# Score matmuls of the sliding-window heads taken in turn from the two halves of the contraction rows, with the mask's two matmuls behind all of them

## The chip, the cores and the metric

The kernel runs on the 8 NeuronCores of one Trainium2 chip, and every core runs the same program on its own 128 of the 1024 tokens (with the tokens before them that it needs). The time is the device time in microseconds (us) of the slowest core, lower is better. The numbers of the trace are those of core 3, the slowest one of the profiled execution.

## What is computed

One layer of a hybrid block. A combined projection feeds a Mamba-2 group of heads and a group of sliding-window attention heads; both are projected out and added to the input, and a gated convolutional feed-forward layer follows. All data are f32. The change is in the attention scores alone:

```python
def band_attention_with_sinks(q, k, v, sinks):
    ...
    qb = q.reshape(b, nc, CHUNK, hkv, grp, d)
    scores = jnp.einsum('bcqkgd,bcskd->bkgcqs', qb, kb).astype(jnp.float32) * (HEAD_DIM ** -0.5)
    key_chunk = jnp.arange(nc)[:, None] - (WINDOW_CHUNKS - 1) + jnp.arange(WINDOW)[None, :] // CHUNK
    valid = (key_chunk >= 0)[None, None, None, :, None, :]
    scores = jnp.where(valid, scores, -jnp.inf)
    ...
    pexp = jnp.exp(scores - m)
    denom = jnp.sum(pexp, axis=-1, keepdims=True) + jnp.exp(sk - m)
    probs = (pexp / denom).astype(v.dtype)
    out = jnp.einsum('bkgcqs,bcskd->bcqkgd', probs, vb)
```

There are 16 query heads and 4 key/value heads of 64 dimensions, chunks of 64 tokens, and a window of two chunks (128 keys).

## The kernel before

The order of the work on each engine is written out by hand, one program for each engine, with semaphores between them. TensorE's program opens with the projections of k, v, C and q, and then goes through ten blocks `b` of the convolved B and x columns. A block is two halves (`block_half`, L1354): each is 24 matmuls of 128x512 into one PSUM bank (three passes over eight slices of the contraction). Between and behind the halves stand small pieces of the scan (`state` L1379, `scan_out` L1403 to L1405, `turn_block` L1365, `repeat_decays` L1390) and of the attention. After the blocks come the late projections, the two output projections (all L1183), and the feed-forward layer: gate (L1183), value (L1461) and down (L1490). The feed-forward weights and those of the output projections come in through SyncE's DMA queue (`raw<-w`, L377) into 18 slots; ScalarE copies the high part of a split weight (L426) and VectorE makes the low part (L738).

The attention has three parts `a`. Part 0 holds the halo tokens and is small; parts 1 and 2 are the core's two chunks of queries, with 128 keys each. For each part:

- `scores(a)` on TensorE stands between the two halves of block 4, 6 or 8. A head has 64 dimensions, so a score matmul contracts over 64 of the 128 rows: `qT` and `kT` hold the heads of one half `s` = 0 in partitions 0 to 63, and those of `s` = 1 in partitions 64 to 127. Parts 1 and 2 have eight such matmuls (L1273), each for a pair of query heads of one key head: 128 queries by 128 keys in f32, which the trace shows as two weight loads (PEld) and two matmul records each. The result of number `n = 4 * s + 2 * m + i` goes to `marks[:, n, :]`: numbers 0 to 3 (the half `s` = 0) lie in one PSUM bank, and 4 to 7 in the next.
- In part 1 a core may have a chunk before its first that doesn't exist. `key_mask` holds -1e28 or 0, and a matmul with the rows of `ones_r` adds it to the first 64 keys of four heads at once (L1275, fp32r, all 128 rows, 256 columns), one for each bank.
- `s_mm` is raised by the last of these. VectorE takes the maxima (`tops`, L849 to L852), ScalarE the exponentials (L471), VectorE scales them (`probs`), TensorE turns them in the next block (`turn_probs` L1281), ScalarE copies them out of PSUM (L477), and TensorE multiplies them by v (`values` L1296).

Of the kernel before, what the change touches and what calls it, by code (L numbers as in the profile page):

```python
# [23 lines left out]
P = 128  # L24
# [8 lines left out]
Q_H, KV_H, HD, CHUNK = 16, 4, 64, 64  # L33
# [117 lines left out]
def over(ap, n):  # L151

    return ap.unsqueeze(1).to_broadcast([ap.shape[0], n, ap.shape[1]])
# [22 lines left out]
def build():  # L176
# [26 lines left out]
    qT, kT, vt, xn = (own[n] for n in ("qT", "kT", "vt", "x_ext_sb"))  # L203
# [83 lines left out]
    marks = flat(pa[:, 2:, :]).rearrange("p (n c) -> p n c", c=P)  # L287
# [12 lines left out]
    part_at = [0, 8 * QPAD, 8 * QPAD + 8 * CHUNK]  # L300
# [62 lines left out]
    with ctx, nc.Block() as block:  # L363
# [809 lines left out]
        def _(pe):  # L1173
            mm, turn = nc.tensor.matmul, nc.tensor.transpose
# [82 lines left out]
            def scores(a):  # L1257
                if a == 0:
                    pe.wait_ge(q_done, 3)
                    pe.wait_ge(acs_done, 1)  # L1260
                else:
                    pe.wait_ge(aT_done, a)
                for s in range(2):
                    rows = slice(s * HD, (s + 1) * HD)
                    for m in range(2):
                        if a == 0:
                            j = 2 * m + s
                            ins = mm(marks[32 * j:32 * j + 32, 0, :], qT[rows, 32 * m:32 * m + 32], kT[rows, m, 0:P], start=True, stop=True)
                            continue
                        for i in range(2):  # L1270
                            n = 4 * s + 2 * m + i
                            qs, ks = part_at[a] + (2 * m + i) * P, a * CHUNK
                            ins = mm(marks[:, n, :], qT[rows, qs:qs + P], kT[rows, m, ks:ks + P], start=a == 2 or n % 4 == 0, stop=a == 2)  # L1273
                    if a == 1:
                        ins = mm(marks[:, 4 * s:4 * s + 4, 0:CHUNK], ones_r[:, :], over(key_mask[:, :], 4), start=False, stop=True)  # L1275
                ins.then_inc(s_mm, 1)

# [235 lines left out]
            for b in range(2 + NK):  # L1513
# [13 lines left out]
                if b in (4, 6, 8):  # L1527
                    scores((b - 4) // 2)
# [159 lines left out]
```

## Time and profile before

| | us |
|---|---|
| median of 3 runs | 391.58 |
| lowest and highest of these | 371.33, 391.79 |
| profiled execution, its own time | 369.6 |
| span of the profiled execution, core 3 | 368.0 |
| spans of the other cores in it | 366.0 to 368.0 |

A span goes from the first to the last instruction of the core; the other 1.6 us of the profiled execution lie around it. PE is TensorE's matmuls, PEld its weight loads, DVE is VectorE, ACT ScalarE, POOL GpSimd and SP SyncE. L12 is line 12 of the kernel before.

### The profile page before, as it was taken

The page shows a single profiled execution, that of the slowest core. Times are in us where ns is not written, and L with a number is a line of the kernel's source. Part 1 is how long each engine was busy: PE and PEld are TensorE (multiplying, and loading weights), DVE is VectorE, ACT ScalarE, POOL GpSimd, SP SyncE. Part 2 cuts the span into 40 slices and gives each one's busy share as a digit, 9 for nine tenths or more (in the row PEclk, how much of TensorE's full clock was granted, in tenths as well). Part 3 has the DMA queues.
Part 4 walks back from the last instruction along what each step waited for, and adds up shares of the span by engine and source line. Part 5 has one row for each costly group of instructions (what it writes and reads, how often), then busy time and mean ns, then how long its engine had stood idle before and what let it go on. Part 6 is the DMA issues. An engine that isn't in the chain of part 4 may idle for free.

```text
span 368.0 us, 7153 instructions; the slowest of 8 cores (366.0 to 368.0 us)
## 1 busy us (share of the span) xinstructions
PE 357.8 (97%) x2305; PEld 309.6 (84%) x2305; DVE 255.0 (69%) x459; ACT 191.6 (52%) x325; POOL 45.2 (12%) x55
## 2 busy tenths in 40 slices
PE   6899999999999999999999999999999999999995
PEld 5798978888887878887888999999888888889983
DVE  1789698887947957495766743147557888788785
ACT  2356472534443543485254363427657666666653
POOL 1000035000027302030302020303000000000000
PEclk9999999999999999999999999999999999999999
DMA  6999995101101010101100899999999999999001
GB/s 156 279 322 339 327 333 185 58 2 57 59 0 43 17 60 0 58 3 58 59 0 2 242 305 345 331 354 323 289 308 282 295 324 322 339 330 331 35 1 59
DMA packets 18452, 66.51 MB, mean 181 GB/s; under 512 B 2224, under 2 KB 2608, under 8 KB 18032
## 3 DMA queue, kind: packets, MB, share of 16 engines
q1 hardware_dynamic: 18272, 66.05, 55.2%
q8 instruction: 20, 0.33, 0.4%
q14 instruction: 16, 0.13, 0.1%
q10 hardware_dynamic: 144, 0.00, 0.0%
HBM read 65.31 MB, written 0.52 MB: 179 GB/s over the span
## 4 chain that ended last, share of the span: by engine, by line
PE 77%; DMA 7%; ACT 6%; issue 4%; DVE 3%; DVEq 0%; SPq 0%; ACTq 0%; POOLq 0%
PE ps_proj L1354 31%; PE ps_proj L1183 20%; PE ps_proj L1461 7%; PE ps_attn L1490 5%; DMA raw<-w 5%; ACT w_hi L426 4%; PE ps_turn L1379 3%; DMA x_first<-x 3%; PE ps_turn L1365 2%; DVE w_lo L738 1%; PE ps_attn L1403 1%; PE ps_proj L1273 1%; PE ps_proj L1296 1%; PE ps_attn L1405 1%; PE ps_proj L1281 1%
## 5 line engine op out<-in xcount | busy, mean ns | idle before, releaser
L1354 PE MATMUL ps_proj<-hT,w_hi 128*128 128x512 f32 x320 | 79.7, 401 | 0.0
L738 DVE TENSOR_TENSOR w_lo<-raw,w_hi 128x1024 fp32r<-128x1024 f32 x54 | 66.4, 1229 | 8.5 <-ACT w_hi L426 5.8
L1354 PEld LDWEIGHTS ps_proj<-hT,w_hi 128*128 128x128 f32 x320 | 58.9, 189 | 13.6 <-issue 0.6
L426 ACT ACTIVATE w_hi<-raw 128x1024 fp32r<-128x1024 f32 x54 | 56.5, 1045 | 3.7 <-DMA raw<-w 3.5
L1183 PEld LDWEIGHTS ps_proj<-h,raw 128*128 128x128 f32 x352 | 42.5, 190 | 1.9 <-issue 0.3
L1183 PE MATMUL ps_proj<-h,raw 128*128 128x130 f32 x352 | 43.0, 275 | 0.1
L921 DVE SCALAR_TENSOR_TENSOR conv<-pre,vec_sb,conv 128x1024 f32<-128x1024 f32 x30 | 40.6, 1352 | 3.2 <-ACT conv L488 1.0
L1354 PE MATMUL ps_proj<-hT,w_lo 128*128 128x512 f32 x160 | 40.7, 396 | 0.0
L1354 PEld LDWEIGHTS ps_proj<-hT,w_lo 128*128 128x128 f32 x160 | 30.1, 188 | 7.3
L1183 PE MATMUL ps_proj<-x_sb,raw 128*128 128x136 f32 (+2 forms) x224 | 33.7, 309 | 2.3 <-DVE x_sb L746 2.0
L1183 PEld LDWEIGHTS ps_proj<-x_sb,raw 128*128 128x128 f32 x224 | 30.8, 190 | 5.5 <-issue 3.9
L1490 PE MATMUL ps_attn<-w_hi,hid 128*128 128x512 f32 x88 | 27.9, 403 | 0.0
L916 DVE TENSOR_TENSOR pre<-ps_proj,rs_x 128x512 f32<-128x512 f32 x20 | 13.7, 686 | 20.0 <-PE ps_proj L1354 19.8
L488 ACT ACTIVATE conv<-pre,vec_sb 128x1024 f32<-128x1024 f32 x10 | 12.4, 1242 | 27.5 <-DVE pre L916 24.8
L1461 PE MATMUL ps_proj<-w_hi,h2s 128*128 128x512 f32 (+1 forms) x96 | 25.5, 391 | 0.5 <-ACT w_hi L426 0.5
L1003 DVE SCALAR_TENSOR_TENSOR cv<-gate,vec_sb,cv 128x128 f32<-128x128 f32 x44 | 15.5, 351 | 11.2 <-ACT cv L517 8.4
L517 ACT ACTIVATE cv<-gate,vec_sb 128x128 f32<-128x128 f32 x22 | 10.8, 492 | 17.2 <-DVE gate L997 17.2
L1490 PEld LDWEIGHTS ps_attn<-w_hi,hid 128*128 128x128 f32 x88 | 15.8, 188 | 3.2
L1461 PEld LDWEIGHTS ps_proj<-w_hi,h2s 128*128 128x128 f32 x96 | 15.9, 189 | 2.9 <-issue 0.6
L681 POOL TENSOR_TENSOR Ce<-Ce,CT 128x260 f32<-128x260 f32 x8 | 8.7, 1085 | 73.3 <-ACT Ce L502 73.3
L1183 PE MATMUL ps_proj<-zy,raw 128*128 128x130 f32 x128 | 15.2, 276 | 0.0
L1183 PEld LDWEIGHTS ps_proj<-zy,raw 128*128 128x128 f32 x128 | 14.6, 190 | 0.3 <-issue 0.3
(228 smaller groups left out, 546.1 us busy)
## 6 DMA issues: line engine op xcount, KB each, us to landing
raw<-w SPq DMA_DIRECT2D x114, 512.0 KB, 8.0
x_sb<-x SPq DMA_DIRECT2D x3, 1024.0 KB, 17.0
x_first<-x SPq DMA_DIRECT2D x2, 512.0 KB, 7.9
x_own<-x_ext SPq DMA_DIRECT2D x1, 520.0 KB, 5.9
out<-o SPq DMA_DIRECT2D x2, 256.0 KB, 2.2
cst_sb<-cst SPq DMA_DIRECT2D x1, 395.0 KB, 14.0
vec_sb<-vec SPq DMA_DIRECT2D x1, 145.0 KB, 10.3
qswap<-qraw SPq DMA_DIRECT2D x4, 34.0 KB
```

The lines of the kernel that those rows point to most:

```text
L426: nc.scalar.activation(w_hi[buf(n)][:, :], raw[slot(SPLIT[n])][:, :], ACT.Copy).then_inc(w_hi_done, 1)
L488: nc.scalar.activation(conv[b % 2][:, :], pre[:, SSM_CONV - 1:], ACT.Identity, bias=one("conv_b", b), scale=tap(b, SSM_CONV - 1)).then_inc ...
L517: nc.scalar.activation(cv[f % 2][:, :], gate_sb[f % 2][:, HALO:], ACT.Identity, bias=one("ffn_b", f), scale=one("ffn_w", f * FFN_CONV + 2) ...
L738: nc.vector.tensor_tensor(w_lo[buf(n)][:, :], raw[slot(SPLIT[n])][:, :], w_hi[buf(n)][:, :].bitcast(F32), ALU.subtract).then_inc(w_lo_done, 1)
L916: nc.vector.tensor_tensor(pre[:, SSM_CONV - 1 + cols.start:SSM_CONV - 1 + cols.stop], pa[:, n, :], rs_x[:, cols], ALU.mult).then_inc(pre_d ...
L921: ins = nc.vector.scalar_tensor_tensor(conv[b % 2][:, :], pre[:, j:j + L], tap(b, j), conv[b % 2][:, :], ALU.mult, ALU.add)
L1003: ins = nc.vector.scalar_tensor_tensor(cv[f % 2][:, :], gate_sb[f % 2][:, j:j + OWN], one("ffn_w", f * FFN_CONV + j), cv[f % 2][:, :], ALU ...
L1183: ins = mm(ps, raw[s][:, k * P:(k + 1) * P], tokens(k), start=k == 0, stop=k == NK - 1)
L1354: ins = mm(pa[:, n, :], weights[wt][:, k * P:(k + 1) * P], hT[:, k, part_, n * 512:(n + 1) * 512], start=k == 0 and wt == "hi" and part_ = ...
L1379: ins = mm(pt[:, 0, 0:STATE], bt[:, t, g, :], xall[j % 2][:, t, :], start=t == 0, stop=t == PRE_T - 1)
L1461: ins = mm(pa[:, 2 + g % 2, 0:width], h2s[:, k, part_, :], w[:, j * width:(j + 1) * width], start=i == 0 and wt == "hi" and part_ == 0 and ...
L1490: ins = mm(pu[:, o_, :], hid[f % DOWN_LAG][:, tok], w[buf(n_)][:, o_ * 512:(o_ + 1) * 512], start=f == 0 and n == 0, stop=last and n == 2)
```

## The change

In parts 1 and 2 the loop over the halves `s` becomes the innermost one: a matmul on rows 0 to 63 is followed by one on rows 64 to 127, and so on. Numbers, operands, destinations and start and stop flags of each matmul stay as they were. The two mask matmuls of part 1 leave the loop over the halves and stand behind all eight. Part 0 keeps its order, in a branch of its own.

```diff
-                for s in range(2):
-                    rows = slice(s * HD, (s + 1) * HD)
-                    for m in range(2):
-                        if a == 0:
+                halves = [(s, slice(s * HD, (s + 1) * HD)) for s in range(2)]
+                if a == 0:
+                    for s, rows in halves:
+                        for m in range(2):
                             j = 2 * m + s
                             ins = mm(marks[32 * j:32 * j + 32, 0, :], qT[rows, 32 * m:32 * m + 32], kT[rows, m, 0:P], start=True, stop=True)
-                            continue
+                else:
+                    for m in range(2):
                         for i in range(2):
-                            n = 4 * s + 2 * m + i
-                            qs, ks = part_at[a] + (2 * m + i) * P, a * CHUNK
-                            ins = mm(marks[:, n, :], qT[rows, qs:qs + P], kT[rows, m, ks:ks + P], start=a == 2 or n % 4 == 0, stop=a == 2)
-                    if a == 1:
+                            for s, rows in halves:
+                                n = 4 * s + 2 * m + i
+                                qs, ks = part_at[a] + (2 * m + i) * P, a * CHUNK
+                                ins = mm(marks[:, n, :], qT[rows, qs:qs + P], kT[rows, m, ks:ks + P], start=a == 2 or n % 4 == 0, stop=a == 2)
+                if a == 1:
+                    for s in range(2):
                         ins = mm(marks[:, 4 * s:4 * s + 4, 0:CHUNK], ones_r[:, :], over(key_mask[:, :], 4), start=False, stop=True)
                 ins.then_inc(s_mm, 1)
```

TensorE's order in block 6, where part 1 stands, before: the state of the scan (L1379), the scores (L1273) with the masks (L1275), and the second half of the block (L1354).

```order
L1379 MATMUL ps_turn<-xall,bt 128x128 x6
L1273 MATMUL ps_proj<-kT,qT 128x128 x4
L1275 MATMUL ps_proj<-key_mask,ones_r 128x4x64
L1273 MATMUL ps_proj<-kT,qT 128x128 x4
L1275 MATMUL ps_proj<-key_mask,ones_r 128x4x64
L1354 MATMUL ps_proj<-hT,w_hi 128x512 x16
L1354 MATMUL ps_proj<-hT,w_lo 128x512 x8
```

The same place after the change; the lines of the kernel are two or three further on (L1382 is the state, L1275 the scores, L1278 the masks, L1357 the block).

```order
L1382 MATMUL ps_turn<-xall,bt 128x128 x6
L1275 MATMUL ps_proj<-kT,qT 128x128 x8
L1278 MATMUL ps_proj<-key_mask,ones_r 128x4x64 x2
L1357 MATMUL ps_proj<-hT,w_hi 128x512 x16
L1357 MATMUL ps_proj<-hT,w_lo 128x512 x8
```

The mask that stood between the two fours has moved behind the second four. In block 8, where part 2 stands, and has no mask, these rows read alike before and after (eight score matmuls in a row); which half each of the eight contracts over is what changes there. The other engines' orders are the same in both.

## Rows read from the trace of the kernel before

**Rows 1.** The page: span, two engines, and the chain by engine.
```profile
span 368.0 us, 7153 instructions; the slowest of 8 cores (366.0 to 368.0 us)
...
PE 357.8 (97%) x2305; PEld 309.6 (84%) x2305; DVE 255.0 (69%) x459; ACT 191.6 (52%) x325; POOL 45.2 (12%) x55
...
PE 77%; DMA 7%; ACT 6%; issue 4%; DVE 3%; DVEq 0%; SPq 0%; ACTq 0%; POOLq 0%
```

**Rows 2.** The chain in order of time: start us, us, what.
```profile
143.59 1.08 PE ps_proj L1273 x8
144.99 1.09 PE ps_proj L1273 x8
...
178.91 1.64 PE ps_proj L1273 x16
```

**Rows 3.** Timeline of PE, part 1: start us, us, engine, line, operation, tiles, xrecords.
```profile
142.08 1.50 PE L1379 MATMUL ps_turn<-xall,bt 128*128 128x128 f32 x12
143.52 1.16 PE L1273 MATMUL ps_proj<-kT,qT 64*128 64x128 f32 x8
144.60 0.39 PE L1275 MATMUL ps_proj<-key_mask,ones_r 128*128 128x256 f32 x1
144.92 1.16 PE L1273 MATMUL ps_proj<-kT,qT 64*128 64x128 f32 x8
146.00 0.39 PE L1275 MATMUL ps_proj<-key_mask,ones_r 128*128 128x256 f32 x1
146.23 3.92 PE L1354 MATMUL ps_proj<-hT,w_hi 128*128 128x512 f32 x16
```

**Rows 4.** Timeline of PE and PEld, part 2.
```profile
178.84 1.71 PE L1273 MATMUL ps_proj<-kT,qT 64*128 64x128 f32 x16
...
180.48 3.58 PEld L1354 LDWEIGHTS ps_proj<-hT,w_hi 128*128 128x128 f32 x16
180.48 3.78 PE L1354 MATMUL ps_proj<-hT,w_hi 128*128 128x512 f32 x15
```

**Rows 5.** Line L1273's matmul records: ns min/median/max, first and last start us.
```profile
L1273 PE MATMUL ps_proj<-kT,qT x32: 272/272/373, 143.5 to 180.3; 64*128 64x128 f32 x32
```

**Rows 6.** Timeline of PE in three instants of part 2: records running at 179.2, 179.6, 180.2.
```profile
178.84 0.60 PE L1273 MATMUL ps_proj<-kT,qT 64*128 64x128 f32 x3
...
179.39 0.49 PE L1273 MATMUL ps_proj<-kT,qT 64*128 64x128 f32 x5
...
179.95 0.49 PE L1273 MATMUL ps_proj<-kT,qT 64*128 64x128 f32 x3
```

**Rows 7.** Timeline of DVE, ACT and POOL around the two parts; in brackets idle time before, releaser.
```profile
146.91 0.68 DVE L916 TENSOR_TENSOR pre<-ps_proj,rs_x 128x512 f32<-128x512 f32 x1
147.23 1.06 ACT L493 ACTIVATE conv<-conv 128x1024 f32<-128x1024 f32 x1
148.52 0.62 POOL L690 TENSOR_SCALAR xd<-conv,vec_sb 128x130 f32<-128x130 f32 x1 [5.14 <-ACT conv L493]
152.12 0.69 DVE L916 TENSOR_TENSOR pre<-ps_proj,rs_x 128x512 f32<-128x512 f32 x1 [4.53 <-PE ps_proj L1354]
153.29 1.24 ACT L488 ACTIVATE conv<-pre,vec_sb 128x1024 f32<-128x1024 f32 x1 [5.00 <-DVE pre L916]
...
186.48 0.69 DVE L916 TENSOR_TENSOR pre<-ps_proj,rs_x 128x512 f32<-128x512 f32 x1 [5.02 <-PE ps_proj L1354]
187.38 1.24 ACT L488 ACTIVATE conv<-pre,vec_sb 128x1024 f32<-128x1024 f32 x1 [5.22 <-DVE pre L916]
```

**Rows 8.** Waits of PE from 143 to 206 us: us in total, times, longest.
```profile
PE ps_proj L1296 <- ACT probT L477: 0.5, 2, 0.3
```

**Rows 9.** Waits of SyncE's DMA queue: us in total, times, longest.
```profile
SPq L369 <- PE ps_proj L1354: 19.9, 1, 19.9
```

**Rows 10.** Timeline of SyncE's queue at the end of the blocks.
```profile
201.24 0.33 SPq L370 DMA_DIRECT2D x_own<-x_ext  x1
201.66 13.54 SPq L377 DMA_DIRECT2D raw<-w  x14
```

**Rows 11.** One stretch: us, busy PE PEld DVE ACT POOL, PEclk, DMA share, GB/s.
```profile
201.60:341.00 139.40, 137.81 (x1008) 125.69 (x1005) 89.71 (x180) 81.22 (x147) 9.79 (x17) 1.00 0.98 310
```

## The prediction, made before the changed kernel ran

> **What bounds the kernel now.** I read the page first: PE is busy 97% of the 368.0 us span and carries 77% of the chain that ended last [rows 1]. Then the chain in order of time, to see whether the score matmuls lie on it: both groups of part 1 (1.08 and 1.09 us) and the one group of part 2 (1.64 us) are pieces of it [rows 2]. Then the timeline of PE around each part, where the reader is to look at the starts, since the records overlap: an instruction costs the step to the next start, not its duration. Last the other engines in the same stretches, to see whether one of them would hold PE up if PE came earlier.
>
> In part 1 PE starts the first four score matmuls (eight records) at 143.52, the first mask at 144.60, the second four at 144.92, the second mask at 146.00, and the block's next half at 146.23 [rows 3]. So a group of eight records costs 1.08 us, the first mask 0.32, the second 0.23, and the whole 2.71 us. In part 2 sixteen records start at 178.84 and the block's half follows at 180.48: 1.64 us [rows 4], where two groups of 1.08 would be 2.16. This is the row on which the forecast rests: without any mask between them the two groups have already overlapped by 0.52 us.
>
> How they overlap is seen in three instants of part 2 [rows 6]. Near its end (179.95 on) three records fill 0.49 us; with 0.272 us for a record [rows 5] they start (0.49 - 0.272) / 2 = 0.11 us apart. That is the pace of one half alone. At the start it is the same after a first step that is longer: three records fill 0.60 us, so the last starts 0.33 after the first, a first step of 0.22 and a step of 0.11. But at 179.6 five records stand in the same 0.49 us: two streams, each at 0.11 us a step. At the place where the half changes, the first records of rows 64 to 127 run beside the last of rows 0 to 63, and neither is slowed. It ends there because the program before then has nothing left for the first half.
>
> **The change part by part.** No instruction is added or taken away: 32 score records, two masks, no DMA, no wait, and the other engines' order stays.
>
> Part 2, alternation alone. Each half has eight records, 0.22 + 6 x 0.11 = 0.88 us from its first to its last start, and 0.20 more until the full-height instruction behind starts (143.52 to 144.60 is that sum, 1.08 [rows 3]). If both halves run side by side all the way, sixteen records cost what eight cost now: 178.84 + 1.08 = 179.92 instead of 180.48. That saves 0.56 us. Bounds: at the least the halves run one behind the other without any overlap, 0.88 x 2 + 0.20 = 1.96 us, which loses 0.32; at the most they overlap wholly, 0.56. I take the upper end, since the five records in 0.49 us [rows 6] are that overlap, shown on these very instructions, and the row without it is that of part 1, where a mask keeps the halves apart.
>
> Sixteen records of two halves fill 1.71 us in part 2 [rows 4], and in strict program order they would fill 0.88 + 0.88 + 0.27 = 2.03 us, the ninth not starting before the eighth. The page "TensorE: Matmul & The Clock Gate" of the Trainium skill, section "Part 3: Packing small matmuls — row/col tiling", says that matmuls do start and end strictly in program order, and that only weight loads are pulled ahead; the trace doesn't agree. By the rows the sum below is 367.8 us, by the page 368.2 (the rival of program order).
>
> Part 1, alternation and masks. The sixteen records again take 1.08 us, so the first mask starts at 144.60, as it does now, with all eight heads behind it. Then the two masks: the one in front of a full-height instruction cost 0.23 us (146.00 to 146.23 [rows 3]). The second follows a full-height one with its load ahead, and its 256 columns are half of a block matmul's 512, whose step is (3.92 - 0.40) / 15 = 0.235 us, where 0.40 is one record's duration and 16 records fill 3.92 [rows 3]: 0.12 us. So the block's half starts at 144.60 + 0.23 + 0.12 = 144.95 instead of 146.23, which saves 1.28 us. Of it, 0.32 - 0.12 = 0.20 is the way back from the mask to a half-height group and out again that is now made once, and 1.08 the second group that lies beside the first. Bounds: without overlap 1.96 + 0.35 = 2.31 us, which saves 0.40; with it 1.28. I take 1.28, by the same row.
>
> What it does to the rest. PE comes to block 6's second half 1.28 us earlier and to block 8's 1.84 us earlier. Would something be late there? After part 1 DVE, ACT and POOL finish what they hold by 147.59, 148.29 and 149.14 and then stand idle until PE's half ends: DVE 4.53 us, and ACT 5.00 behind DVE [rows 7]. After part 2 the same places show 5.02 and 5.22 us [rows 7]. The idle time shrinks to some 3.2 and 4.5 us and still covers it; the cover would be gone only beyond a gain of 4.5 us. Everything behind, the maxima and exponentials too, is released by PE and moves with it. The only wait of PE on another engine between 143 and 206 us is 0.5 us in two places, from the turned probabilities to their copy [rows 8]; both ends of it move together, so it stays.
>
> After the blocks the weights come in. SyncE's queue waits 19.9 us for PE's last block [rows 9], issues `x_own` at 201.24 and the weights from 201.66 on [rows 10]; from there to 341 us the DMA share is 0.98 and PE is busy 137.8 of 139.4 us [rows 11]. The two are so near to each other that a gain on PE alone would be lost to the DMA. But the stream's start hangs on PE's last block and moves by the same 1.84 us, so stream and PE keep their places to each other, to the end.
>
> Sum: 0.56 + 1.28 = 1.84 us, 0.5% of the profiled execution's 369.6 us: 367.8 us. The three runs shown have a median of 391.58 and a lowest of 371.33; two of them are some 20 us longer than the profiled one, which nothing in its rows explains, and the sum stands against the profiled one. Against the lowest run it would be 369.5.
>
> **The rivals.**
> *Alternation overlaps no more than the order before did.* PE would have to reach ahead for only as far as it did at 179.4, with the records of one head (two) on the same half in the way. For it: one place of overlap was seen, not a whole stretch. Against it: there several records of one half lay ahead of the first of the other, in an alternating order only two. Price: part 2 keeps its 1.64 us; part 1 becomes 1.64 + 0.35 = 1.99 instead of 2.71 and saves 0.72. Time: 368.9 us.
> *Matmuls start in program order.* A head is two records, one behind the other on its half, so a head's second record would hold up the other half's first. The first head of each half then pays its first step alone: 0.22 us more in each part, 0.44 in all. For it: no row shows alternating heads. Against it: 1.71 us instead of 2.03 [rows 4]. Time: 368.2 us. It is the rule of the page named above.
> *The gain is made on PE and given back.* The stream of weights would have to take as long from 201 us on as it can and end at 341 whatever PE does. For it: the DMA share of 0.98 [rows 11]. Against it: the queue's wait of 19.9 us on PE [rows 9] shows who starts it. Price: all of 1.84. Time: 369.6 us, no change.
> *Slower: each change of half costs like a change of height.* The step from a half-height group to a full-height instruction is 0.20 us instead of 0.11, and the first step inside a new group 0.22 [rows 3, 6]. If an alternating order paid both at each of the eight heads, a part would cost 8 x 0.42 = 3.4 us: part 2 loses 1.7, part 1 (3.4 + 0.35 against 2.71) loses 1.0. Time: 372.3 us. It decides from the point at which a change of half costs over 0.2 us. Against it stands the change of half that is in the trace, which cost less than nothing (1.64 for 2.16). The Trainium skill's page "TensorEngine Tiling (Array Packing)", section "Key Properties", has it that only a change of the tiling mode drains the array, not a change of tile within it; the 1.64 us agree.
>
> **How the numbers follow.** Whole overlap, kept to the end: 0.64, at 367.8. Program order: 0.07, at 368.2. No more overlap than before: 0.14, at 368.9. Given back: 0.11, at 369.6. Slower: 0.04, at 372.3. The likeliest gives the forecast, 367.8. The unknown costs reach from a saving of 0.08 (no overlap in either part, 0.40 - 0.32) to 1.84. To this comes the difference between executions: the spans of the cores differ by 2.0 us [rows 1], and the lowest run by 1.7 from the profiled one. So the range goes from 366.2 (1.6 under the forecast) to 371.2 (369.5, with the smallest saving, and 1.7 more). A measurement of this kernel can tell about 2%, 7.4 us, from no change, and no case reaches that: within 2% 0.95; faster by over 2% 0.03 and slower 0.02 are left for what I haven't seen.
>
> **What would show it right or wrong.** In the timeline of the changed kernel the sixteen records of each part fill about 1.16 us, as eight do now, and at any instant inside five or six stand in 0.49 us; the first mask of part 1 starts 1.08 us after the first record, the two masks stand together, and the block's half follows some 0.35 us later; part 2's block half starts 1.08 us after its first record. DVE's idle time ahead of its L916 shrinks from 4.5 and 5.0 to about 3.2 and 4.5, and `x_own` is issued 1.8 us earlier against the start of the blocks. It is wrong if sixteen records fill more than 1.3 us, if PE gets a new wait between 147 and 206 us, or if `x_own` comes earlier and the end doesn't.

## The result, and the profile after

The changed kernel has a median of 368.88 us (14 runs, 367.44 to 419.12); the kernel before has 391.33 in the same comparison (14 runs, 369.15 to 421.46). An execution in which some cores show a lower mean granted clock (mostly 0.92) is some 20 us longer or more, whichever kernel it is, and 8 of the 14 were such before but 5 of the 14 after, so the two medians can't be set against each other and the ratio is taken between the others. That ratio is 0.9955, with a 95% interval from 0.9937 to 0.9973: 0.45% less, or 1.7 us (1.0 to 2.3) of about 370. The changed kernel is faster by a small amount that the comparison tells from none, and within 2%.

The page of the changed kernel, whose slowest core is now core 5 (before it was core 3 [rows 1]):

```profile
span 367.2 us, 7153 instructions; the slowest of 8 cores (362.8 to 367.2 us)
...
PE 357.5 (97%) x2305; PEld 309.4 (84%) x2305; DVE 254.5 (69%) x459; ACT 191.6 (52%) x325; POOL 44.1 (12%) x55
...
PE 82%; ACT 6%; issue 4%; DVE 3%; DMA 3%; DVEq 0%; SPq 0%; ACTq 0%; POOLq 0%
```

The chain is PE's as before. The span is only 0.8 us shorter, less than the ratio says. The reason lies ahead of the change: when the first matmul of the blocks starts. Here are the first and last start of the blocks' matmuls and of the down projection's, first of the kernel before, on core 3:

```profile
L1354 PE MATMUL ps_proj<-hT,w_hi x320: 390/397/580, 48.8 to 198.9; 128*128 128x512 f32 x160
...
L1490 PE MATMUL ps_attn<-w_hi,hid x88: 387/394/486, 283.6 to 363.7; 128*128 128x512 f32 x88
```

and of the changed kernel, on core 5:

```profile
L1357 PE MATMUL ps_proj<-hT,w_hi x320: 390/397/582, 50.2 to 198.4; 128*128 128x512 f32 x160
...
L1493 PE MATMUL ps_attn<-w_hi,hid x88: 387/394/486, 283.1 to 363.3; 128*128 128x512 f32 x88
```

From the blocks' first start to the down projection's last it was 363.7 - 48.8 = 314.9 us, and is 363.3 - 50.2 = 313.1: 1.8 us less. In this execution core 5 came to its blocks 1.4 us later than core 3 did before, with the same instructions up to there; its granted clock was 0.80, 0.50 and 0.85 in the three stretches of 2 us from 12 to 18 us, where core 3 had 1.00 in each, which may be the reason and was not tested. The stretch from first to last is the measure of the experiments below, since it leaves out what happens ahead of the blocks; on the eight cores it is 314.88 to 314.99 us before and 313.06 to 313.09 after.

The timeline of PE in part 1 of the changed kernel, and in part 2 (start us, us, then engine, line, operation, tiles, records):

```profile
144.90 1.16 PE L1275 MATMUL ps_proj<-kT,qT 64*128 64x128 f32 x16
146.00 0.51 PE L1278 MATMUL ps_proj<-key_mask,ones_r 128*128 128x256 f32 x2
146.34 3.91 PE L1357 MATMUL ps_proj<-hT,w_hi 128*128 128x512 f32 x16
...
178.94 1.16 PE L1275 MATMUL ps_proj<-kT,qT 64*128 64x128 f32 x16
180.03 4.02 PE L1357 MATMUL ps_proj<-hT,w_hi 128*128 128x512 f32 x16
```

Sixteen records fill the 1.16 us that eight filled in [rows 3]. Part 1 costs 146.34 - 144.90 = 1.44 us, where it was 2.71, and part 2 costs 1.09 instead of the 1.64 of [rows 4]. One instant of part 2, at 179.40, shows six records in half a microsecond, as against three and five in [rows 6]:

```profile
179.15 0.50 PE L1275 MATMUL ps_proj<-kT,qT 64*128 64x128 f32 x6
```

VectorE's waits for PE behind the two parts, and PE's only wait on another engine from 143 to 206 us, answer to [rows 7] and [rows 8]:

```profile
152.23 0.69 DVE L916 TENSOR_TENSOR pre<-ps_proj,rs_x 128x512 f32<-128x512 f32 x1 [3.25 <-PE ps_proj L1357]
...
186.02 0.69 DVE L916 TENSOR_TENSOR pre<-ps_proj,rs_x 128x512 f32<-128x512 f32 x1 [4.47 <-PE ps_proj L1357]
```

```profile
PE ps_proj L1299 <- ACT probT L477: 0.5, 2, 0.3
```

VectorE still waits for PE, 1.3 and 0.55 us less than before, and PE waits for nothing new. SyncE's queue issues `x_own`, which answers to [rows 10], and the stretch in which the weights come in answers to [rows 11]:

```profile
200.78 0.33 SPq L370 DMA_DIRECT2D x_own<-x_ext  x1
```

```profile
201.10:340.50 139.40, 137.81 (x1007) 125.63 (x1005) 89.68 (x180) 81.17 (x146) 9.79 (x17) 1.00 0.96 312
```

Against the start of the blocks `x_own` comes at 200.78 - 50.24 = 150.5 us, where it came at 201.24 - 48.85 = 152.4. Behind it PE is busy as long as before, 137.81 of 139.40 us: the stream of weights has moved with the blocks and holds nothing back.

### The profile page after: what moved, and what is told of

It reads as the page before. It is cut to its first block, busy times and chain, and to the rows that moved or that the text cites. A ratio compares the mean times of both kernels' runs of the same rounds, so it can differ in the third digit from the quotient of the medians.

```text
span 367.2 us, 7153 instructions; the slowest of 8 cores (362.8 to 367.2 us)
## 1 busy us (share of the span) xinstructions
PE 357.5 (97%) x2305; PEld 309.4 (84%) x2305; DVE 254.5 (69%) x459; ACT 191.6 (52%) x325; POOL 44.1 (12%) x55
## 4 chain that ended last, share of the span: by engine, by line
PE 82%; ACT 6%; issue 4%; DVE 3%; DMA 3%; DVEq 0%; SPq 0%; ACTq 0%; POOLq 0%
PE ps_proj L1357 31%; PE ps_proj L1183 24%; PE ps_proj L1464 7%; PE ps_attn L1493 5%; ACT w_hi L426 4%; PE ps_turn L1382 3%; DMA x_first<-x 3%; PE ps_turn L1368 2%; DVE w_lo L738 1%; PE ps_attn L1406 1%; PE ps_turn L1314 1%; PE ps_proj L1299 1%; PE ps_attn L1408 1%; PE ps_proj L1284 1%; PE ps_attn L1407 1%
## 5 line engine op out<-in xcount | busy, mean ns | idle before, releaser
L1357 PE MATMUL ps_proj<-hT,w_hi 128*128 128x512 f32 x320 | 79.7, 401 | 0.0
L1357 PEld LDWEIGHTS ps_proj<-hT,w_hi 128*128 128x128 f32 x320 | 58.8, 188 | 13.6 <-issue 0.6
L1357 PE MATMUL ps_proj<-hT,w_lo 128*128 128x512 f32 x160 | 40.7, 396 | 0.0
L1183 PE MATMUL ps_proj<-x_sb,raw 128*128 128x136 f32 (+2 forms) x224 | 35.0, 317 | 2.0 <-DVE x_sb L746 2.0
L1183 PEld LDWEIGHTS ps_proj<-x_sb,raw 128*128 128x128 f32 x224 | 32.0, 195 | 5.1 <-issue 2.8
L1357 PEld LDWEIGHTS ps_proj<-hT,w_lo 128*128 128x128 f32 x160 | 30.1, 188 | 7.3
```

What stands on the lines that cost most here:

```text
L1183: ins = mm(ps, raw[s][:, k * P:(k + 1) * P], tokens(k), start=k == 0, stop=k == NK - 1)
L1357: ins = mm(pa[:, n, :], weights[wt][:, k * P:(k + 1) * P], hT[:, k, part_, n * 512:(n + 1) * 512], start=k == 0 and wt == "hi" and part_ = ...
```

## The experiments

The theory: records that use different halves of the array's rows run side by side, each half at its own 0.11 us a record, as long as the other half's next record is near enough in the program; a full-height instruction between them ends that. What the two parts save reaches the end whole. The rivals are those of the prediction. Numbers below are from core 0, whose mean granted clock was 0.995 or more in every trace that is read here; "first to last" is the stretch defined above (314.9 us before, 313.1 after).

**Masks behind, halves one after the other.**

```diff
                 else:
-                    for m in range(2):
-                        for i in range(2):
-                            for s, rows in halves:
+                    for s, rows in halves:
+                        for m in range(2):
+                            for i in range(2):
```

> Masks moved behind all eight heads of part 1, halves one after the other in both parts. Measured by the steps in PE's timeline: from the first score record to the next half of the block, 2.71 us before and 1.44 after in part 1, 1.64 and 1.09 in part 2; and from the first matmul of the blocks to the last of the down projection, 314.9 before and 313.1 after. Theory (the halves' rows work side by side where both are in reach): part 1 costs what part 2 cost before, plus the two masks, 1.64 + 0.34 = 1.98 us; part 2 stays at 1.64; first to last 314.2. Rival (the gain in part 1 is that of the moved mask, alternation adds little): part 1 at about 1.5 us. Rival (program order): part 1 at 2.3 us.

Part 1 in its timeline:

```profile
142.56 1.71 PE L1275 MATMUL ps_proj<-kT,qT 64*128 64x128 f32 x16
144.20 0.50 PE L1278 MATMUL ps_proj<-key_mask,ones_r 128*128 128x256 f32 x2
144.54 3.90 PE L1357 MATMUL ps_proj<-hT,w_hi 128*128 128x512 f32 x16
```

Part 1 costs 1.98 us and its sixteen records fill 1.71, which is what part 2 had before [rows 4]; part 2 stayed at 1.64. First to last is 314.2. So the moved mask alone gives 2.71 - 1.98 = 0.73 us of part 1's gain, and the alternation the other 0.54, as in part 2.

**Only part 2 alternates.** Part 1 with its masks is that of the kernel before:

```diff
+                elif a == 1:
+                    for s, rows in halves:
+                        for m in range(2):
+                            for i in range(2):
+                                ...
+                        ins = mm(marks[:, 4 * s:4 * s + 4, 0:CHUNK], ones_r[:, :], over(key_mask[:, :], 4), start=False, stop=True)
                 else:
                     for m in range(2):
                         for i in range(2):
                             for s, rows in halves:
...
```

> Only part 2 alternates; part 1 and its masks stand as before the change. Theory: part 1 2.71 us, part 2 1.09 us, and blocks' first to down's last 314.9 - 0.55 = 314.35 us: the gain of part 2 alone reaches the end whole. Rival (given back behind the blocks): part 2 1.09 us and first to last 314.9.

Part 2 in its timeline:

```profile
177.17 1.16 PE L1283 MATMUL ps_proj<-kT,qT 64*128 64x128 f32 x16
178.26 4.02 PE L1362 MATMUL ps_proj<-hT,w_hi 128*128 128x512 f32 x16
```

Part 1 cost 2.71 us, part 2 1.09, and first to last was 314.35 us (the blocks' first matmul at 47.18, the last of the down projection at 361.53). The 0.55 us of part 2 are all there at the end; they were not given back.

**The half changes after two heads.**

```diff
                     for m in range(2):
-                        for i in range(2):
-                            for s, rows in halves:
+                        for s, rows in halves:
+                            for i in range(2):
```

> The half changes after two heads (four records) instead of after one, masks behind, in both parts. Theory (PE starts a record of the other half while up to four of the first stand ahead of it, as in part 2 before, where the ninth started with the fifth): the overlap is whole or nearly so, part 2 at 1.1 to 1.2 us and part 1 at 1.4 to 1.6. Rival (matmuls start in program order): part 2 at about 1.75 us and part 1 at 2.1. Rival (a change of half costs something by itself): fewer changes, so less than the 1.09 and 1.44 of one head each.

Part 1 and part 2 in its timeline:

```profile
142.44 1.26 PE L1275 MATMUL ps_proj<-kT,qT 64*128 64x128 f32 x16
143.63 0.50 PE L1278 MATMUL ps_proj<-key_mask,ones_r 128*128 128x256 f32 x2
143.97 3.90 PE L1357 MATMUL ps_proj<-hT,w_hi 128*128 128x512 f32 x16
...
176.58 1.26 PE L1275 MATMUL ps_proj<-kT,qT 64*128 64x128 f32 x16
177.77 4.01 PE L1357 MATMUL ps_proj<-hT,w_hi 128*128 128x512 f32 x16
```

1.53 and 1.19 us: one step of 0.10 more than with the change of half after each head, in either part. In program order each group of four records would wait for the last start of the group before: 0.44 + 0.44 + 0.33 + 0.33 = 1.54 us to the last start and 1.81 to its end, where the trace has 1.26. The first instant of part 2, read at 176.60, shows it directly:

```profile
176.58 0.39 PE L1275 MATMUL ps_proj<-kT,qT 64*128 64x128 f32 x2
```

Two records already run, and they started 14 ns apart, where the next record of the same half starts 0.21 us after the first. So the second is the first of the other half, and PE started it while three records of the first half, earlier in the program, had yet to start. In part 2 before, the ninth record started 6 ns after the fifth, ahead of three others too. Fewer changes of half are not cheaper, and first to last, 313.3 us, is 0.2 longer than with a change after each head.

**A mask behind each head.** Part 1 adds the mask to each head alone, so that the height changes sixteen times:

```diff
                                 ins = mm(marks[:, n, :], qT[rows, qs:qs + P], ...)
-                if a == 1:
-                    for s in range(2):
-                        ins = mm(marks[:, 4 * s:4 * s + 4, 0:CHUNK], ones_r[:, :], over(key_mask[:, :], 4), start=False, stop=True)
+                                if a == 1:
+                                    ins = mm(marks[:, n, 0:CHUNK], ones_r[:, :], key_mask[:, :], start=False, stop=m == 1 and i == 1)
```

> Part 1 adds the mask to each head alone (eight masks of 64 columns), each right behind its head, so the height of the contraction changes sixteen times instead of twice; part 2 as after the change. Theory (a change between half height and full height keeps the two from overlapping, a change of half doesn't): a head costs 0.21 + 0.20, its mask 0.32 less the time of 192 columns, 0.09: eight heads about 5.1 us against 1.44, and blocks' first to down's last 313.1 + 3.7 = 316.8 us, so a loss reaches the end as a gain does. Rival (the price of the old order was only the halves' lack of overlap, a change of height costs nothing): part 1 about 2.6 us, first to last 314.3.

The first two heads and the end of part 1 in its timeline:

```profile
142.00 0.49 PE L1275 MATMUL ps_proj<-kT,qT 64*128 64x128 f32 x2
142.41 0.30 PE L1277 MATMUL ps_proj<-key_mask,ones_r 128*128 128x64 f32 x1
142.64 0.48 PE L1275 MATMUL ps_proj<-kT,qT 64*128 64x128 f32 x2
143.05 0.30 PE L1277 MATMUL ps_proj<-key_mask,ones_r 128*128 128x64 f32 x1
...
147.04 5.53 PE L1356 MATMUL ps_proj<-hT,w_hi 128*128 128x512 f32 x16
```

A head with its mask takes 0.64 us, and part 1 takes 5.04, as expected (5.1). Two records at 0.11 and a mask of 64 columns at 0.03 (an eighth of a block matmul's step of 0.235) would take 0.25, so the two changes of height cost 0.39 us, some 0.2 each, and there is no overlap. The mask adds onto what the head has just written, but that isn't needed to explain the step: the 0.20 us from a head's last record to its mask is also the step from part 2's last record to the block's matmul, which writes another bank. But first to last is 318.3 us, not 316.8. The last row shows where: 16 records of the block behind fill 5.53 us, where they fill 3.91 in the changed kernel. The stretches of this part, with the granted clock (the columns are us, busy time of PE, PEld, DVE, ACT, POOL, PEclk, DMA share, GB/s):

```profile
144.00:146.00 2.00, 2.00 (x10) 1.51 (x11) 2.00 (x3) 1.58 (x2) 0.00 (x0) 1.00 0.00 0
146.00:148.00 2.00, 2.00 (x9) 1.53 (x10) 0.07 (x1) 0.76 (x1) 0.62 (x1) 0.78 0.71 238
148.00:150.00 2.00, 2.00 (x6) 1.60 (x5) 0.00 (x0) 0.00 (x0) 0.00 (x0) 0.50 0.06 25
```

After five microseconds of heads with masks between them the granted clock fell from 2.4 to 1.2 GHz and came back soon after 150 us. The 1.5 us beyond the expectation are the block's matmuls at half the clock, and the 3.6 us of part 1 reached the end besides. The clock fell in the same place on the other five cores whose mean was 0.99 or more, on four of them before part 1 was over (5.36 to 6.36 us there); first to last is 318.3 us on cores 1 and 4, and 319.7 to 319.8 on cores 2, 3 and 5, where the low clock lasted about twice as long.

**The same alternation where the halves are columns.** If the theory holds, it should hold for matmuls whose outputs lie in the upper or lower half of the partitions: the value matmuls and the scan's output.

```diff
             def values(a):
-                for s in range(2):
-                    rows = slice(s * HD, (s + 1) * HD)
-                    for m in range(2):
...
+                for m in range(2):
+                    for i in range(1 if a == 0 else 2):
+                        for s in range(2):
+                            rows = slice(s * HD, (s + 1) * HD)
...
             def scan_out(j):
-                for h in range(2):
-                    rows = slice(h * SSM_P, (h + 1) * SSM_P)
...
+                for t in range(3):
+                    for h in range(2):
+                        rows = slice(h * SSM_P, (h + 1) * SSM_P)
...
```

> The change, and the same alternation where the two halves are columns of the array: the value matmuls (half of the output's rows after each head, L1299 of the changed kernel) and the scan's output matmuls (L1406 to L1408, the two heads step by step). Theory: there too one half alone goes at 0.11 us a record and two halves side by side at the same pace each. Values: sixteen records start within 0.13 + 6 x 0.11 = 0.79 us instead of 1.28, 0.49 saved in each of parts 1 and 2. Scan: twelve records within 0.16 + 4 x 0.11 = 0.60 instead of 0.88, 0.28 saved in each of eight. Sum 0.98 + 2.24 = 3.2 us: blocks' first to down's last 313.1 - 3.2 = 309.9 us, ratio to the kernel before (370.1 - 1.8 - 3.2) / 370.1 = 0.986. Rival (column halves share one PSUM bank here and can't alternate): no gain, 313.1 us and 0.9955. Rival (another engine becomes late in the blocks, since each block loses 0.3 us more): the steps shrink as said, but PE gets waits and first to last stays above 311.5.

> The change and the value matmuls alone. Theory: 16 records of a part within 0.79 us instead of 1.28; blocks' first to down's last 313.1 - 0.98 = 312.1 us. Rival (no alternation of column halves): 313.1.

> The change and the scan's output matmuls alone. Theory: 12 records within 0.60 us instead of 0.88; blocks' first to down's last 313.1 - 2.24 = 310.9 us. Rival (no alternation of column halves, or another engine late): 312.5 or more.

From the timeline of the kernel with both, on core 0 (L1408 and L1410 are the scan's output there):

```profile
164.15 0.66 PE L1408 MATMUL ps_attn<-W,xall 128*64 128x130 f32 x8
164.65 0.39 PE L1410 MATMUL ps_attn<-Ce,S 128*64 128x130 f32 x4
164.97 1.09 PE L1284 MATMUL ps_proj<-cst_sb,prob 128*128 128x128 f32 x8
...
167.33 1.09 PE L1299 MATMUL ps_proj<-probT,vt 128*64 128x128 f32 x16 [0.27 <-ACT probT L477]
168.35 4.02 PE L1357 MATMUL ps_proj<-hT,w_hi 128*128 128x512 f32 x16
```

and the same place of the changed kernel, on core 5, with the first and the last row of the scan's output:

```profile
166.85 0.44 PE L1406 MATMUL ps_attn<-W,xall 128*64 128x130 f32 x2
...
167.62 0.39 PE L1408 MATMUL ps_attn<-Ce,S 128*64 128x130 f32 x2
167.94 1.09 PE L1284 MATMUL ps_proj<-cst_sb,prob 128*128 128x128 f32 x8
...
170.30 1.55 PE L1299 MATMUL ps_proj<-probT,vt 128*64 128x128 f32 x16 [0.27 <-ACT probT L477]
```

From the scan's first start to the next line it is 0.82 us instead of 1.09, and sixteen value records fill 1.09 us instead of 1.55. First to last on core 0: 312.3 with the values alone (312.1 expected), 310.95 with the scan alone (310.9), 310.2 with both (309.9). Column halves alternate as row halves do, although both halves here write the same PSUM bank, and PE gets no new wait in the blocks; in the values 0.46 us were saved a part where 0.49 were expected. Core 1 is an exception: with both, first to last is 311.7 us there, and its granted clock was 0.50 from 107 to 109 us, with PE busy all the time; core 5 shows the same (311.7) in the last of the runs below. The kernel with the scan alone ran once here, in 365.34 us; two executions of the kernel before that can be set beside it took 369.10 and 369.24.

The kernel with both was timed in this run and twice more, once with the scan alone beside it:

> The kernel of the fifth run once more, for a time from executions in which all cores keep the full clock: there none had it. Theory (the 3.0 us that the blocks and the values lost in its trace reach the end): ratio to the kernel before (370.1 - 1.8 - 3.0) / 370.1 = 0.987. Rival (only the profiled cores show it): 0.9955, that of the change alone.

> The kernel of the seventh run, timed: the change and the scan's output matmuls. Theory: (370.1 - 1.8 - 2.15) / 370.1 = 0.989. Rival: 0.9955.

> The same kernel on another occasion, since in the two before no execution had all cores at full clock. Theory: 0.987 of the kernel before. Rival: 0.9955, that of the change alone.

None of the 23 executions of this kernel can be set beside those from which the 0.9955 comes, so no such ratio is to be had for it, and whether that is its own doing stays open. What is left is like against like. In the first of the three comparisons its cores with a mean granted clock of 0.999 or more (28) have a median span of 362.0 us, those of the kernel before (45) 366.9: 4.9 us less, 0.987. Its executions have medians of 385.9 against 391.4 us in the first comparison, 386.4 against 390.6 in the second and 385.8 against 391.1 in the third, each against executions of the same kind: 0.986, 0.989 and 0.987. The scan alone has 387.2 against 390.6, 0.991 (95% interval 0.987 to 0.994). These lie near the 0.987 and 0.989 that were expected, and not near the rival's 0.9955. The kernel with both and the changed one were not run against each other.

## Why the prediction was right, and where not

The savings, their causes and their way to the end came as forecast. The step that failed is the last one of the sum, the base from which the saving was taken, together with what the prediction said a measurement can tell.

- *Part 2, alternation: right.* 0.56 us forecast, 1.64 - 1.09 = 0.55 measured, by itself in the second experiment too. The upper bound was the right one to take, and the five records in 0.49 us [rows 6] the right row to take it from.
- *Part 1, alternation and masks: right in its sum.* 1.28 forecast, 2.71 - 1.44 = 1.27 measured. The prediction split it into 0.20 for the change of height and 1.08 for the overlap. By the first experiment 0.73 come with the moved mask, since without it the halves overlap by half already, and 0.54 with the alternation.
- *Reaching the end: right.* 1.84 forecast, 314.9 - 313.1 = 1.8 in the trace. VectorE's idle time went to 3.25 and 4.47 us, for 3.2 and 4.5; no wait came up; the weights' stream moved along.
- *The rivals.* No more overlap than before: against it, part 2 at 1.09. Program order: against it, the two heads each, 1.19 where it gives 1.75. Given back: against it, 0.55 us of part 2 alone at the end. Slower by changes of half: against it, 1.09 with seven changes and 1.19 with three. A change of height has the price that this rival spoke of, some 0.2 us, and for a change of half none shows.
- *What failed: the base of the sum.* The step "the sum stands against the profiled one" took the saving from the one profiled execution, 369.6 us. That was a low one: the six executions of before that the ratio uses are 369.15 to 371.33 us, with a median of 370.1, and the nine of the changed kernel are 367.44 to 368.97, with a median of 368.5. The saving of 1.84 taken from 370.1 is 368.3; from 369.6 it came out as 367.8, which is 0.7 us below what was measured (368.5). The other base that the prediction had, the lowest timed run of 371.33, misses by 1.0 to the other side (369.5), and set against that run a forecast of 367.8 claims 3.5 us, twice the 1.7 that were measured. The executions of one kernel spread over 2.2 us, more than the whole saving, so neither single one could be the base. That the median of all, 368.88, lies as near is in part luck: the 14 executions reach to 419.12, and the prediction had no term for the long ones, which it had seen twice and left unexplained.
- *What failed with it: what a measurement can tell.* The step "a measurement of this kernel can tell about 2%, 7.4 us, from no change" was wrong by a factor of about ten: the interval of the ratio is 0.18% to either side, so that 0.45% is a real gain, of the 0.50% that the sum gave. The forecast gave 0.95 to "within 2%" and so put no chance on the way the kernel would go, though its own terms had one sign and the trace repeats them on all cores to 0.01 us.

## What to carry to other kernels

Matmuls that use half of the array's rows or columns should change half after each head, not after each group: the halves then run side by side, and here eight pairs cost what eight single ones did. Instructions of another height between them cost twice, by the change itself and by the overlap that they end, so collect them behind the group. Where a short piece on the bounding engine repeats to 0.01 us on all cores, forecast the sign from it however small it is, and take the base time from several executions.

## What the runs showed of the hardware

- A change between half height and full height costs about 0.2 us, an estimate from the kernel with a mask behind each head (a head and its mask, with two changes, take 0.64 us, where the steps without a change add up to 0.25); for a change of half no cost shows (1.09 us with seven in a part, 1.19 with three).
- TensorE starts matmuls out of program order between the halves: in the kernel with two heads each, sixteen records fill 1.26 us, where strict order gives 1.81, and a record passes three that stand ahead of it.
- PE counted as busy all the time did not keep the clock: in the kernel with a mask behind each head the profile has PE busy 2.00 of 2.00 us from 144 to 146, and the granted clock then fell to 0.50, so that 16 block matmuls filled 5.53 us instead of 3.91. The masks in between cost more than their own steps.
